# Two feed-forward stages whose first gate products take unnormed tokens

## The edit

For the first two feed-forward stages the two gate products of the first weight unit take tokens that have their gain but neither root nor shift (`gained`, in a part of the hidden tile that is free until then), split as the residuals come. TensorE's order after the mixer becomes: first gate product, sums, the products of the shift column with the same weights (48 matmuls of two columns), spread of the roots, second gate product, then the up products on the normed tokens as before. ScalarE copies both results out of PSUM, VectorE multiplies them by the spread roots, and ScalarE's Silu adds the shift's products as its bias. The norm of all eight chunks stays. In the pooling mixer the sums of squares go from VectorE to GpSimd; one modulation unit of 256 rows moves from the first feed-forward stage to the attention ahead of the mixer's output, so that the gain is known by chunk 4.

```diff
@@ -106,7 +106,7 @@
         w_cols(("in", c), A["mix_in_w"][0], c * 256, 256)
             ada("ada", *ada0.pop(0))
-    for _ in range(5):
+    for _ in range(6):
         ada("ada", *ada0.pop(0))
@@ -210,6 +210,7 @@
         sm = sbr("sm", [P, 2, 16])
         dum = sbr("dum", [P, 1])
+        bsh = sbr("bsh", [P, 4])
         shift_h, shift_l = sbr("shift_h", [P, 8], F32R), sbr("shift_l", [P, 8], F32R)
@@ -242,7 +243,7 @@
               pr[:, :, :, :].rearrange("p a b c -> p (a b c)")[:, 0:1024].rearrange("p (t c) -> p t c", t=4)]
         first.close()
-        hidden = {}
+        hidden, gained = {}, {}
         for f in (1, 2, 3, 4):
@@ -250,6 +251,7 @@
                 band = sb("band", [P, NBAND], F32, part)
             hidden[f] = sb(f"hh{f}", [P, NF, T], F32R, part), sb(f"hl{f}", [P, NF, T], F32R, part)
+            gained[f] = hidden[f][1][:, 6:14, :], hidden[f][1][:, 14:22, :]
             part.close()
@@ -367,7 +369,7 @@
                             e.wait_ge(*AF["silu c"])
                         else:
-                            e.wait_ge(*VA[(i, 0) if kk else (i - 1 if units[i - 1].kind == "ada" else i - 2, 1)])
+                            e.wait_ge(*VA[(i, 0) if kk else (max(p for p in range(i) if units[p].kind == "ada"), 1)])
                             e.scalar_tensor_tensor(out=acc[:, :], in0=w, scalar=col, in1=acc[:, :], op0=ALU.mult,
@@ -731,13 +733,13 @@
             e.scalar_tensor_tensor(out=xT[:, c, :], in0=pb[bank], scalar=coef, in1=xT[:, c, :], op0=ALU.mult,
-        def act_square(e, stage, c):
+        def act_square(e, stage, c, added=VF):
             if c > 2:
-                e.wait_ge(*VF["square", stage, c - 2])
+                e.wait_ge(*added["square", stage, c - 2])
             dst = ssum if c == 0 else tmp[2 + c % 2]
@@ -1194,6 +1196,8 @@
                 if s == 7:
                     dve_units(e, of["in", 4] + 6)
+                if s == 10:
+                    dve_units(e, of["in", 4] + 7)
                 if s == 13:
@@ -1229,23 +1233,79 @@
                 dve_finish(e, of[name, n])
-        def pe_norm(e, stage, i):
+        NORMED = {1: ("out", 0, 16), 2: ("pool", 1, 32)}
+        GATE_BANK, GATE_COPY = (5, 4), (tmp[3], ssum)
+        def act_gained(e, f, c):
+            stage, layer, o = NORMED[f]
+            if c == 0:
+                e.wait_ge(*VF["factors", stage])
+                if f == 2:
+                    e.wait_ge(*MM["pool", "shift", 1])
+                e.copy(shift_h[:, :], ada[layer][:, 24:32]).then_inc(*AX.up(("shift", f)))
+            e.wait_ge(*VF[stage, "residual", c])
+            act_split_x(e, ("pre", f), c, cf[:, o + c:o + c + 1], gained[f][0])
+        def dve_gained(e, f, c):
+            stage, layer, o = NORMED[f]
+            if c == 0:
+                e.wait_ge(*AX["shift", f])
+                e.tensor_tensor(shift_l[:, :], ada[layer][:, 24:32], shift_h[:, :].bitcast(F32), ALU.subtract).then_inc(
+                    *VX.up(("shift", f)))
+            dve_split_x(e, ("pre", f), c, cf[:, o + c:o + c + 1], *gained[f])
+        def act_gate_copy(e, f, i):
+            e.wait_ge(*(ST["sums", NORMED[f][0]] if i else VF["square", NORMED[f][0], 7]))
+            e.wait_ge(*MM[f, i])
+            e.copy(GATE_COPY[i][:, :], pb[GATE_BANK[i]]).then_inc(*AE.up(("gate", f, i)))
+        def act_out_gained(e, c):
+            for x in {4: range(5)}.get(c, range(c, c + 1) if c > 4 else ()):
+                act_gained(e, 1, x)
+        def dve_out_gained(e, c):
+            if c == 4:
+                e.wait_ge(*VA["m", 0, 4])
+                dve_factors(e, 16, "gf0", ada[0], 4, "out")
+            for x in {4: range(5)}.get(c, range(c, c + 1) if c > 4 else ()):
+                dve_gained(e, 1, x)
+        def pe_first_gates(e, f):
+            stage = NORMED[f][0]
+            u = of[f, 1, 0]
+            hi, lo = halves(u)
+            e.wait_ge(*WLO[u])
+            pe_proj(e, GATE_BANK[0], u, 0, *gained[f], ("pre", f)).then_inc(*MM.up((f, 0)))
             e.wait_ge(*VF["square", stage, 7])
             pe_sums(e, stage, ssum, 1, T)
+            e.wait_ge(*VX["shift", f])
+            for cc in range(2):
+                for k in range(NC):
+                    sh, sl = (x[:, k:k + 1].broadcast_to([P, 2]) for x in (shift_h, shift_l))
+                    m = mm3(e, pb[3][:, 2 * cc:2 * cc + 2], hi[:, k, cc * P:(cc + 1) * P], lo[:, k, cc * P:(cc + 1) * P],
+                            sh, sl, k == 0, k == NC - 1)
+            m.then_inc(*MM.up(("shifted", f)))
             e.wait_ge(*VF["inverse", stage])
-            pe_spread(e, stage, i, 1, T, 6)
+            pe_spread(e, stage, 1, 1, T, 6)
+            pe_proj(e, GATE_BANK[1], u, P, *gained[f]).then_inc(*MM.up((f, 1), ("w", u)))
+        def dve_shifted(e, f):
+            e.wait_ge(*MM["shifted", f])
+            e.tensor_copy(bsh[:, :], pb[3][:, 0:4]).then_inc(*VF.up(("shifted", f)))
         def gate_read(f, i):
-            return (VF if f > 2 else AF)["gate", f, i]
+            return (VF if f > 2 or i < 2 else AF)["gate", f, i]
                 e.wait_ge(*WLO[u])
-                if g == 0:
-                    if f > 2:
-                        e.wait_ge(*VF[2 if f == 3 else "mo", "residual", 5])
+                if g == 0 and f < 3:
+                    pe_first_gates(e, f)
+                elif g == 0:
+                    e.wait_ge(*VF[2 if f == 3 else "mo", "residual", 5])
                     pe_proj2(e, (0, 1), u, xh, xl, stage, [(f, 0), (f, 1)])
@@ -1264,7 +1324,9 @@
                     i = 2 * g + cc
                         e.wait_ge(*VF["up", f, i - 2])
-                    pe_proj(e, 2 + cc, u, cc * P, xh, xl).then_inc(*MM.up((f, "up", i), *([("w", u)] if cc else [])))
+                    elif f < 3:
+                        e.wait_ge(*VF["shifted", f])
+                    pe_proj(e, 2 + cc, u, cc * P, xh, xl, stage if f < 3 and i == 0 else None).then_inc(*MM.up((f, "up", i), *([("w", u)] if cc else [])))
                     if i == 0 and f == 3:
@@ -1295,7 +1357,10 @@
             t = tmp[i % 2][:, :]
-            if f < 3:
+            if f < 3 and i < 2:
+                e.wait_ge(*VF["gate", f, i])
+                e.activation(t, t, ACT.Silu, bias=bsh[:, 2 * i:2 * i + 1]).then_inc(*AF.up(("gate", f, i)))
+            elif f < 3:
                 e.wait_ge(*MM[f, i])
@@ -1341,7 +1406,11 @@
             e.wait_ge(*MM[f, i])
                 e.wait_ge(*VX[f, i - 2])
-            e.tensor_tensor(tmp[i % 2][:, :], pb[i % 2], rsx, ALU.mult).then_inc(*VF.up(("gate", f, i)))
+            if f < 3:
+                e.wait_ge(*AE["gate", f, i])
+                e.wait_ge(*VX[NORMED[f][0], 6 + i])
+            src, roots = (GATE_COPY[i][:, :], pb[6]) if f < 3 else (pb[i % 2], rsx)
+            e.tensor_tensor(tmp[i % 2][:, :], src, roots, ALU.mult).then_inc(*VF.up(("gate", f, i)))
@@ -1363,7 +1432,7 @@
                     e.wait_ge(*ST["spread", "memory"])
                     e.wait_ge(*VF["roots"])
-                if g == 0 and f > 2:
+                if g == 0:
                     dve_gate(e, f, 0)
@@ -1411,6 +1480,7 @@
                 e.wait_ge(*VF["factors", 1])
+                e.wait_ge(*MM["shifted", 1])
                 e.copy(shift_h[:, :], ada[1][:, 0:8]).then_inc(*AX.up("shift"))
@@ -1486,7 +1556,8 @@
             act_root(e, 1, 0, 1, T, D)
             for c in range(NC):
-                act_square(e, "pool", c)
+                act_square(e, "pool", c, GP)
+                act_gained(e, 2, c)
@@ -1512,12 +1583,16 @@
                 if c == 1:
                 if c:
-                    dve_square(e, "pool", c - 1)
-            dve_square(e, "pool", NC - 1)
+                    dve_gained(e, 2, c - 1)
+            e.wait_ge(*GP["square", "pool", 6])
+            e.wait_ge(*AF["square", "pool", 7])
+            e.tensor_tensor(ssum[:, :], ssum[:, :], tmp[3][:, :], ALU.add).then_inc(*VF.up(("square", "pool", 7)))
+            dve_gained(e, 2, NC - 1)
             e.dma_start(band[:, :], A["band"]).then_inc(*LAND["band"].landed("band"))
+            pool_squares(e, "pool", [tmp[2][:, :], tmp[3][:, :]])
@@ -2352,14 +2427,18 @@
             act_mix_in(e)
             act_first_attention(e)
-            act_mix_out(e, "out")
+            act_mix_out(e, "out", act_out_gained)
+            act_gate_copy(e, 1, 0)
             act_root(e, "out", 1, 1, T, D)
             act_norm(e, "out", xh, T, lambda c: ada[0][:, 24 + c:25 + c])
+            act_gate_copy(e, 1, 1)
             table(e, ACT.Silu)
             act_pool(e)
+            act_gate_copy(e, 2, 0)
             act_root(e, "pool", 1, 1, T, D)
             act_norm(e, "pool", xh, T, lambda c: ada[1][:, 24 + c:25 + c])
+            act_gate_copy(e, 2, 1)
             table(e, ACT.Silu)
@@ -2380,17 +2459,16 @@
             dve_mix_in(e)
             dve_first_attention(e)
-            dve_mix_out(e, "out", lambda c: ada[0][:, 16 + c:17 + c])
-            e.wait_ge(*VA["m", 0, 4])
```

(11 more changed lines are left out.)

## The program it belongs to

```python
def rms_norm(x, g):   # x: 512 x 1024
    return x * rsqrt(mean(x * x, axis=-1) + 1e-6) * g
hn = rms_norm(h, norm_ffn_g[layer]) * (1 + sc2) + sh2       # modulate
h = h + g2 * ((silu(hn @ ffn_w1[layer]) * (hn @ ffn_w3[layer])) @ ffn_w2[layer])   # 1024 -> 2816 -> 1024
```

## The kernel as it stood

| what | value |
|---|---|
| median of 3 executions | 2252.47 us (2251.66 to 2252.79) |
| profiled execution: its own time; its span | 2253.71 us; 2251.8 us |
| mean granted TensorE clock | 0.985 |
| TensorE matmuls, busy (share of the span) | 2181.5 us (97%) |
| VectorE, busy | 1059.6 us (47%) |
| ScalarE, busy | 751.3 us (33%) |
| GpSimd, busy | 78.5 us (3%) |
| TensorE's part of the chain of work that ended last | 88% |

### One profiled run, no edit

How to read it: one execution, slowest core, us unless ns; L and a number is a source line. 1 busy time by engine, 2 the same in 40 slices (tenths; PEclk the granted TensorE clock), 3 DMA queues, 4 the chain that set the end, 5 groups by cost and what they waited for, 6 DMA issues and landing times.

```text
span 2251.8 us, 26108 instructions
## 1 busy us (share of the span) xinstructions
PE 2181.5 (97%) x11162; PEld 1784.2 (79%) x11162; DVE 1059.6 (47%) x1426; ACT 751.3 (33%) x1131; POOL 78.5 (3%) x76
## 2 busy tenths in 40 slices
PE   6989989999998999999999999999999999999999
PEld 4778778888887888888888888877776677888887
DVE  5757655555536333333533433363475456343322
ACT  4335332222233222232332222323456545222211
POOL 0000000000000000000111000000000002101000
PEclk9999999999998999999999999999999999999999
DMA  9430445655531323223233232333100021333322
GB/s 353 132 101 21 135 146 176 198 168 196 183 104 57 94 94 107 94 84 108 94 94 94 94 103 86 107 101 117 38 1 1 19 75 57 94 94 101 100 93 81
DMA packets 190899, 236.00 MB, mean 105 GB/s; under 512 B 4096, under 2 KB 175392, under 8 KB 190656
## 3 DMA queue, kind: packets, MB, share of 16 engines
q1 hardware_dynamic: 189696, 230.42, 31.9%
q0 software_dynamic: 1088, 3.92, 0.5%
HBM read 231.31 MB, written 2.10 MB: 104 GB/s over the span
## 4 chain that ended last, share of the span: by engine, by line
PE 88%; DVE 6%; ACT 3%; SPq 1%; DMA 1%; issue 1%; DVEq 0%; ACTq 0%
PE ps L408 25%; PE ps L410 25%; PE ps L409 25%; PE ps L681 3%; PE ps L611 2%; PE ps L716 1%; DVE wl L357 1%; ACT pr L640 1%; SPq L775 1%; PE ps L2048 1%; PE ps L2093 1%; PE ps L387 1%; DVE tmp L540 1%; ACT wh L345 1%; PE ps L501 1%
## 5 line engine op out<-in xcount | busy, mean ns | idle before, releaser
L408 PE MATMUL ps<-xh,wh 128*128 128x512 f32 x1768 | 697.5, 395 | 15.7 <-DVE xl L552 8.0
L409 PE MATMUL ps<-xl,wh 128*128 128x512 f32 x1768 | 691.5, 391 | 0.0
L410 PE MATMUL ps<-xh,wl 128*128 128x512 f32 x1768 | 691.4, 391 | 0.0
L357 DVE TENSOR_TENSOR wl<-raw,wh 128x2048 fp32r<-128x2048 f32 (+1 forms) x170 | 379.0, 2230 | 483.2 <-ACT wh L345 483.1
L345 ACT CAST wh<-raw 128x2048 fp32r<-128x2048 f32 (+1 forms) x170 | 314.5, 1850 | 330.2 <-PE ps L410 254.3
L408 PEld LDWEIGHTS ps<-xh,wh 128*128 128x128 f32 x1768 | 333.4, 189 | 90.6 <-issue 15.1
L410 PEld LDWEIGHTS ps<-xh,wl 128*128 128x128 f32 x1768 | 333.2, 188 | 70.9
L409 PEld LDWEIGHTS ps<-xl,wh 128*128 128x128 f32 x1768 | 333.4, 189 | 70.5 <-issue 1.4
L408 PE MATMUL ps<-hh,wh 128*128 128x512 f32 x704 | 274.2, 389 | 0.0
L410 PE MATMUL ps<-hh,wl 128*128 128x512 f32 x704 | 274.0, 389 | 0.0
L409 PE MATMUL ps<-hl,wh 128*128 128x512 f32 x704 | 274.0, 389 | 0.0
(11 more groups left out here) (341 smaller groups left out, 1804.8 us busy)
## 6 DMA issues: line engine op xcount, KB each, us to landing
raw<-in_ffn_w SPq DMA_DIRECT2D x52, 1024.0 KB, 5.4
raw<-in_ada_w SPq DMA_DIRECT2D x40, 1024.0 KB, 5.4
raw<-in_ffn_wg SPq DMA_DIRECT2D x22, 1024.0 KB, 5.4
raw<-in_ffn_wu SPq DMA_DIRECT2D x22, 1024.0 KB, 5.4
raw<-in_ffn_w SPq DMA_DIRECT2D x16, 896.0 KB, 4.9
raw<-in_ffn_wd SPq DMA_DIRECT2D x16, 896.0 KB, 4.9
raw<-in_w_in SPq DMA_DIRECT2D x10, 1024.0 KB, 5.3
raw<-in_ffn_wd SPq DMA_DIRECT2D x8, 1024.0 KB, 5.3
```

Of the source, the lines that this page charges most:

```text
L357: e.tensor_tensor(wl[s][:, 0:n], r[:, 0:n], wh[s][:, 0:n].bitcast(F32), ALU.subtract).then_inc(*WLO.up(i))
L408: e.matmul(dst, ah, bh, start=start, stop=False)
L409: e.matmul(dst, ah, bl, start=False, stop=False)
L410: return e.matmul(dst, al, bh, start=False, stop=stop)
```

## Forecast, written ahead of the run

The prediction took the kept chain from spread to up products as the bound, delayed by a later spread: about 8.5 us lost in the first stage and 8 us in the second, 2252.5 + 16.5 = 2269 us, between 2260 and 2277 us.

## Timing with the edit

Change in run time: +1.1%.

The changed kernel takes 2279.4 us (median of 4, 2278.1 to 2280.0) against 2252.6 us (median of 4): ratio 1.0109, 95% interval 1.0097 to 1.0122. It is slower by about 27 us, where 16.5 us were forecast. (The ratio is the recorded estimate with its interval; the bare quotient of the two medians is 1.0119.) The profiled execution has a span of 2277.7 us, 25.9 us more than before.

A forecast was written before the change was run, and what follows sets the result against it.

The forecast's parts named there:

- The forecast of the mechanism: Mixer's end to up products: TensorE needs only 10.9 us for gate products; the kept 16.1 us chain starts after a later spread.
- ScalarE's copy of the second gate: On the chain from spread to up products: the copy adds an estimated 0.6 us.
- sums and spread: On TensorE around the shift matmuls, first stage: sums about 1 us, spread of the roots 1.6 to 2.1 us.
- the size of the shift matmuls: Ahead of the spread: 48 matmuls at the pooling stage's 0.116 us each cost 5.6 us.
- The clock behind the gap: Up products after TensorE idles about 11 us: the clock may lag, as at 0.81 behind the old gap; 0.7 us.
- 8.5 us forecast: First stage: spread 7.3 us later, copy 0.6 us and clock 0.7 us lose about 8.5 us.
- GpSimd's sums come later there: Second stage: first gate product hides partly under the residuals, but GpSimd's sums come later; about 8 us lost in all.
- The way to the other side: Both stages: with up weights and normed chunks ready, each wins about 5 us, about 2242 us; chance of faster 0.09.
- the hidden gap: First stage, TensorE between mixer's last product and first up product: some 11 us to win.

## Review

### Why the direction was right and the size too small

**Main cause.** The kernel became about 27 us slower, 25.9 us in the profiled executions. The change puts one gate product and 48 shift matmuls ahead of the spread of the roots, and the up products start a fixed 16 us behind that spread: eight normed chunks, Silu table, cast and low half of the up weights, one after the other. The spread ends 9.7 us later in the first stage, and in the second 9.5 us later after the last residual; the tail stays at 16.1 to 16.5 us. These two later spreads are 19.2 us of the 25.9 us. Two runs show that it is the place of the shift matmuls and not their work. With the shift matmuls behind the second gate product, all work kept, the kernel took 2261.6 us, ratio 1.0034 instead of 1.0109; with them left out altogether it took 2261.3 us. With the tail cut instead (cast and low half of the up weights ahead of the norm) and the spread left late, it took 2256.6 us, ratio 1.0013.

**The forecast of the mechanism held.** It said that TensorE needs little time of its own between the mixer and the up products, that the tail is kept, and that the spread moves. ScalarE's copy of the second gate was put at 0.6 us on the chain; the tail grew by 0.4 us. For sums and spread it took about 1 us and 1.6 to 2.1 us, where the rows it names show 1.54 and 2.09 us; they took 0.79 and 1.93 us, so little hangs on it.

**The step that failed is the size of the shift matmuls.** The forecast took 0.116 us each, the mean of 138 matmuls of the pooling stage, most of them of 256 columns, at a granted clock of 1.00, and so 5.6 us a stage. They took 7.7 us (292.8 to 300.5 us) in the first stage and 9.4 us (714.55 to 723.98 us) in the second, 5.9 us more in all. The pace was right only for about the first half of them in the first stage and the first 8 in the second; then the granted clock fell to half, and each took 0.213 us. The forecast had asked about the clock behind an idle gap, not inside a stretch in which TensorE shows 100% busy. This alone explains 5.9 us of the 9.4 us by which the profile's 25.9 us exceed the forecast 16.5 us.

**The clock behind the gap was too small a term.** 0.7 us was put on it. In the first stage some eight of the first up matmuls ran at 0.43 us instead of 0.227 us, and the stretches from the first up product on are longer by 1.8 us in the first stage and 1.3 us in the second.

**The second stage's later residuals got no term.** The forecast named only that GpSimd's sums come later there. From the sums ahead of the pooling mixer to its last residual the changed kernel takes 25.6 us against 22.9 us, 2.8 us more. On VectorE a split of a gained chunk now stands ahead of each of the last six residuals. The split ahead of the first of these adds 0.7 us; the other five take the place of additions of much the same length, but a split takes 1.11 to 1.27 us where GpSimd adds squares beside it, and 0.74 us without. In the chain four of the splits are longer for it, by 1.7 us together. Together the first stage lost 11.9 us against 8.5 us forecast, the second 14.0 us against 8 us.

**The way to the other side was overrated.** The forecast said 2242 us if the up weights and chunks were ready in time. With the cast ahead of the norm TensorE's waits for the up weights were gone, and the time was 2256.6 us, 0.13% above the kernel before. The shift matmuls at falling clock and a second gate product whose first matmuls take 0.43 us use up what the hidden gap would give: in that run's trace the first up product starts 22.9 us after the mixer's last product, against 22.5 us in the kernel before, and in the second stage 46.4 us after the sums ahead of the pooling mixer, against 44.9 us.

**Left open.** Of the 0.34% that remain with the shift matmuls moved, the parts were read from the trace and not run apart: 1.6 us for the first gate product ahead of the first stage's spread, 0.5 us for each tail, 2.3 us from the first stage's up products to the next sums, where the first up matmuls run at half clock, and 2.8 us for the later residuals of the pooling mixer. Why the clock falls among the shift matmuls was not tried apart either. A kernel with early cast and a bias copy that no up product waits for was not tried.

### What to carry to other kernels

Before work is moved into a gap, follow what ends the gap: if the gap closes by a chain on other engines, work put ahead of the chain's first link, on the queue of the engine that has to start it, lengthens it, however idle that engine was (here by 9.7 and 9.5 us). Put such work behind the link that starts the chain, or shorten the chain first, here by casting the next weights before the norm and not after. And a consumer moved to go with it (here the bias copy) must not stand ahead of the critical work on its own queue: when the shift matmuls were first moved behind the second gate product, VectorE's copy of their result held back the low half of the up weights, and that gave back 2 us of the first stage.

### What the runs showed of the hardware

Matmuls with two moving columns are paced by something other than their columns: 0.11 us each at full clock, about half of the 0.227 us that 512 columns take. Each has a weight load of its own (56 loads beside 58 matmuls in the window of 8.50 us). At half clock they stand 0.213 us apart. The Trainium skill's page "TensorE: Matmul & The Clock Gate", section "LDWEIGHTS (loading the stationary operand)", gives a load of 128 columns as 128/1.2, that is 107 ns. The trace agrees at full clock, with 0.11 us between starts, and not at half clock, with 0.213 us; that the loads set the pace is a reading and was not tried.

The granted clock fell from 2.4 to 1.2 GHz while TensorE ran such matmuls back to back, behind about half of the 48 in the first stage and behind 8 in the second; with them left out the stretch from 292.0 to 300.5 us, which then holds the second gate product, was granted 1.00. In the changed kernel TensorE counts as busy for 8.50 of 8.50 us while the clock falls. The Trainium skill's page "TensorE: Matmul & The Clock Gate", section "What's actually happening", says that a gate sets the clock by how busy the engine has been lately. The trace agrees on the two levels, with 0.11 us and 0.213 us a matmul; busy in the profile's sense did not keep the clock up here.

VectorE's splits were slowed beside GpSimd's additions in the pooling mixer. The splits of VectorE (hl, two inputs from SBUF) stretch while GpSimd adds squares, its residuals (xT, one input from PSUM) do not:

```profile
702.03 0.74 DVE L758 SCALAR_TENSOR_TENSOR hl<-xT,cf,hl 128x512 fp32r<-128x512 f32 x1
...
705.28 1.12 DVE L758 SCALAR_TENSOR_TENSOR hl<-xT,cf,hl 128x512 fp32r<-128x512 f32 x1
706.32 0.74 DVE L733 SCALAR_TENSOR_TENSOR xT<-ps,cf,xT 128x512 f32<-128x512 f32 x1
706.98 1.12 DVE L758 SCALAR_TENSOR_TENSOR hl<-xT,cf,hl 128x512 fp32r<-128x512 f32 x1
```

```profile
698.69 1.27 POOL L1602 TENSOR_TENSOR ssum<-ssum,tmp 128x512 f32<-128x512 f32 x1 [15.80 <-ACT tmp L744]
...
706.10 1.45 POOL L1602 TENSOR_TENSOR ssum<-ssum,tmp 128x512 f32<-128x512 f32 x1 [0.25 <-ACT tmp L744]
```

The Trainium skill's page "GPSIMD Engine Reference", section "1. Specifications", says that GpSimd shares its SBUF interfaces with VectorE and contends with VectorE instructions that have two SBUF inputs. The trace agrees, with 0.74 us growing to 1.11 to 1.27 us; GpSimd's own addition took 1.27 us beside VectorE's mixing and 1.44 to 1.45 us beside splits and residuals.
